# Feed-forward weights multiplied as plain float32 in place of split parts

### What is the reference?

```python
h = x + concat(diff_attention(n), stick_breaking(n)) @ w_out      # n = rms_norm(x); q, k, v = n @ w_in
m = rms_norm(h, norm_ffn_g)
y = h + (silu(m @ w_gate) * (m @ w_up)) @ w_down                  # 1024 -> 2816 -> 1024
y = rms_norm(y, norm_final_g)                                     # all float32; keys and values are outputs too
```

### What does the change do?

The weights go from their places straight to TensorE as float32. The high and low copies of weights, of hg (h times the gain) and of hidden are gone, with the joins. hg is now made by GpSimd, the scaling of the gate by VectorE out of the bank, and a place is free for the next load when TensorE has used it.

```diff
-            def unit_high(i, bank, x, begins, input_made):
-                wait_split(pe, i)
-                w = split(ff_hi, i).rearrange("p (k n) -> p k n", n=P)
-                for e in range(w.shape[1]):
-                    input_made(e)
-                    nc.tensor.matmul(ps[:, bank, 0:2 * TOK], w[:, e], x[:, e], start=(begins and e == 0), stop=False)
-            def unit_low(i, bank, x, ends):
-                w = split(ff_lo, i).rearrange("p (k n) -> p k n", n=P)
-                for e in range(w.shape[1]):
-                    last = nc.tensor.matmul(ps[:, bank, 0:TOK], w[:, e], x[:, e], start=False,
-                                            stop=(ends and e == w.shape[1] - 1))
-                last.then_inc(unit_used, 1)
+            def unit_products(i, bank, x, begins, ends, input_made=None):
+                wait_unit(pe, i)
+                w = unit(i)
+                for e in range(w.shape[1]):
+                    if input_made:
+                        input_made(e)
+                    last = nc.tensor.matmul(ps[:, bank, 0:TOK], w[:, e], x[:, e], start=(begins and e == 0),
+                                            stop=(ends and e == w.shape[1] - 1))
+                last.then_inc(unit_used, 1)
...
-                if before[i] is not None and before[i] >= U_FF:
-                    wait_split(sp, before[i])
-                elif before[i] is not None:
+                if before[i] is not None:
                     sp.wait_ge(unit_used, before[i] + 1)
...
+            for j in range(KD):
+                pool.wait_ge(h_done, j + 1)
+                nc.gpsimd.tensor_scalar(hg[:, j], hT[:, j], t["gain"][:, KD + j:KD + j + 1], None,
+                                        ALU.mult).then_inc(hg_done, 1)
...
-                join(gate_in[:, f % FF_SLOTS], ff_bank(2 * f), gate_summed)
+                nc.vector.tensor_tensor(gate_in[:, f % FF_SLOTS], ps[:, ff_bank(2 * f), 0:TOK], rstd_row[:],
+                                        ALU.mult).then_inc(gate_scaled, 1)
...
+                nc.vector.tensor_tensor(hidden[:, f], ps[:, ff_bank(2 * f + 1), 0:TOK], gated[:, f % FF_SLOTS],
                                         ALU.mult).then_inc(product_done, 1)
...
-                join(yT[:, j], ff_bank(2 * NF + j), y_joined)
-                if j == 0:
-                    dve.wait_ge(row_done, 1)
-                dve.wait_ge(y_joined, j + 1)
-                nc.vector.tensor_tensor(yT[:, j], yT[:, j], rstd_row[:], ALU.mult).then_inc(y_scaled, 1)
+                nc.vector.tensor_tensor(yT[:, j], ps[:, ff_bank(2 * NF + j), 0:TOK], rstd_row[:],
+                                        ALU.mult).then_inc(y_scaled, 1)
```

More of the change, by code:

```diff
@@ L568, in attend_and_feed @@
     EXTRA = 2
-    SPLIT, FF_SLOTS, FF_BANKS = 6, 4, 6
+    FF_SLOTS, FF_BANKS = 4, 6
     SUM_BANKS = (0, 7)
     Y_PARTS = [(a, min(3, KD - a)) for a in range(0, KD, 3)]
-    POOL_EVERY = 3
     K_PLACES = KD * T // UNIT
@@ L615, in attend_and_feed @@
             ring_b = attention_only("ring_b", [P, EXTRA, UNIT])
-        ff_hi, ff_lo = sbuf("ff_hi", [P, SPLIT, UNIT], F32R), sbuf("ff_lo", [P, SPLIT, UNIT], BF16)
-        hg, hg_bf = sbuf("hg", [P, KD, 2 * TOK], F32R), sbuf("hg_bf", [P, KD, TOK], BF16)
+        hg = sbuf("hg", [P, KD, TOK])
         rstd_row = sbuf("rstd_row", [P, TOK])
         hT = sbuf("hT", [P, KD, TOK])
-        gate_in, up_in = sbuf("gate_in", [P, FF_SLOTS, TOK]), sbuf("up_in", [P, FF_SLOTS, TOK])
-        gated, product = sbuf("gated", [P, FF_SLOTS, TOK]), sbuf("product", [P, FF_SLOTS, TOK])
-        hidden, hidden_bf = sbuf("hidden", [P, NF, 2 * TOK], F32R), sbuf("hidden_bf", [P, NF, TOK], BF16)
+        gate_in, gated = sbuf("gate_in", [P, FF_SLOTS, TOK]), sbuf("gated", [P, FF_SLOTS, TOK])
+        hidden = sbuf("hidden", [P, NF, TOK])
         ps = ctx.enter_context(nc.psum_tensor("ps_attend", [P, 8, BANK], F32))
@@ L648, in attend_and_feed @@
         h_done, h_squared, h_summed, h_ms = sem("h_done"), sem("h_squared"), sem("h_summed"), sem("h_ms")
[L649 to L652, removed]
+        h_rstd, hg_done, row_done, gate_scaled = (sem(n) for n in ("h_rstd", "hg_done", "rstd_row_done", "gate_scaled"))
         h_added, h_diagonals, h_spread = sem("h_added"), sem("h_diagonals"), sem("h_spread")
         y_added, y_diagonals, y_spread = sem("y_added"), sem("y_diagonals"), sem("y_spread")
-        gate_done, product_done = sem("gate_done"), sem("product_done")
-        hidden_hi_done, hidden_lo_done, hidden_bf_done = sem("hidden_hi_done"), sem("hidden_lo_done"), sem("hidden_bf_done")
-        y_joined, y_scaled = sem("y_joined"), sem("y_scaled")
+        gate_done, product_done, y_scaled = sem("gate_done"), sem("product_done"), sem("y_scaled")
         y_done, y_squared, y_summed, y_ms, y_rstd, y_gained, y_normed = (
@@ L704, in ff_bank @@
             return 1 + n % FF_BANKS
[L706 to L718, removed]
         def pv_group_freed(G):
@@ L830, in _ @@
             to_rstd(o_stats[0:OWN_S, 1, 1], head_ms, head_rstd, 2)
[L832 to L839, removed]
-            to_rstd(ms[:], h_ms, h_rstd, 2)
[L841 to L856, removed]
+            for j in range(KD):
+                pool.wait_ge(h_done, j + 1)
+                nc.gpsimd.tensor_scalar(hg[:, j], hT[:, j], t["gain"][:, KD + j:KD + j + 1], None,
+                                        ALU.mult).then_inc(hg_done, 1)
+            to_rstd(ms[:], h_ms, h_rstd, 2)
             to_rstd(ms[:], y_ms, y_rstd, 2)
@@ L1001, in _ @@
                     first_stage(head, part)
[L1003 to L1009, removed]
             def gate(f):
@@ L1015, in gate @@
                 nc.scalar.activation(gated[:, f % FF_SLOTS], gate_in[:, f % FF_SLOTS], ACT.Silu).then_inc(gate_done, 1)
-            def hidden_high(f):
-                act.wait_ge(product_done, f + 1)
-                nc.scalar.copy(hidden[:, f, 0:TOK], product[:, f % FF_SLOTS]).then_inc(hidden_hi_done, 1)
             def y_square(j):
@@ L1031, in _ @@
                 act.wait_ge(h_done, j + 1)
-                gain = t["gain"][:, KD + j:KD + j + 1]
-                nc.scalar.activation(hg[:, j, 0:TOK], hT[:, j], ACT.Copy, scale=gain).then_inc(hg_hi_done, 1)
                 nc.scalar.activation(sq[:, j], hT[:, j], ACT.Square).then_inc(h_squared, 1)
-                nc.scalar.activation(hg_bf[:, j], hT[:, j], ACT.Copy, scale=gain).then_inc(hg_bf_done, 1)
-                if 1 <= j <= SPLIT:
-                    high_part(U_FF + j - 1)
             for f in range(NF):
[L1039 to L1049, removed]
-            for j in range(KD):
[L1051 to L1055, removed]
+                gate(f)
+            for j in range(KD):
+                y_square(j)
         @block.vector
@@ L1244, in rstd_diagonals, with gate_scale @@
                                             ALU.mult).then_inc(diagonals_done, 1)
[L1246 to L1263, removed]
+            def gate_scale(f):
                 dve.wait_ge(unit_used, U_FF + 2 * f + 1)
@@ L1266, in gate_join, with multiply @@
                     dve.wait_ge(gate_done, f - FF_SLOTS + 1)
-                join(gate_in[:, f % FF_SLOTS], ff_bank(2 * f), gate_summed)
-            def up_join(f):
+                nc.vector.tensor_tensor(gate_in[:, f % FF_SLOTS], ps[:, ff_bank(2 * f), 0:TOK], rstd_row[:],
+                                        ALU.mult).then_inc(gate_scaled, 1)
+            def multiply(f):
                 dve.wait_ge(unit_used, U_FF + 2 * f + 2)
-                join(up_in[:, f % FF_SLOTS], ff_bank(2 * f + 1), up_summed)
-            def multiply(f):
                 dve.wait_ge(gate_done, f + 1)
[L1275 to L1278, removed]
+                nc.vector.tensor_tensor(hidden[:, f], ps[:, ff_bank(2 * f + 1), 0:TOK], gated[:, f % FF_SLOTS],
                                         ALU.mult).then_inc(product_done, 1)
[L1281 to L1284, removed]
             for j in range(KD):
@@ L1288, in _ @@
                 nc.vector.tensor_tensor(hT[:, j], ps[:, 4 + j % 4, 0:TOK], t["x_mine"][:, j], ALU.add).then_inc(h_done, 1)
-                if j >= 1:
-                    gained_low(j - 1)
                 if j >= 2:
                     add_squares(j - 1, h_squared, h_added)
[L1293 to L1299, removed]
-                low_part(U_FF + 2 * f + SPLIT)
-                if f == 0:
-                    rstd_diagonals(h_rstd, h_diagonals)
-                if f == 1:
-                    dve.wait_ge(h_spread, 1)
-                    nc.vector.tensor_copy(rstd_row[:], ps[:, 0, 8:8 + TOK]).then_inc(row_done, 1)
-                up_join(f)
-                if f < NF - 1:
-                    low_part(U_FF + 2 * f + SPLIT + 1)
-                if f >= 1:
-                    multiply(f - 1)
-                if f >= 2:
-                    hidden_low(f - 2)
+            tokens_ms(h_summed, h_ms)
+            rstd_diagonals(h_rstd, h_diagonals)
+            dve.wait_ge(h_spread, 1)
```

(58 more changed lines are left out.)

### What does the profiler show before the change?

One profiled execution on the slowest core, in us unless ns is written; L12 is line 12 of the kernel. 1 busy time (PEld: TensorE's weight loads), 2 busy tenths in 40 slices (PEclk: granted clock), 3 DMA queues, 4 the chain that ended last, 5 costly groups with the idle time before them and its releaser, 6 DMA issues. The chain is left out here.

```text
span 498.7 us, 7446 instructions; the slowest of 8 cores (495.4 to 498.7 us)
## 1 busy us (share of the span) xinstructions
PE 448.0 (90%) x3007; PEld 389.3 (78%) x3007; DVE 290.9 (58%) x405; ACT 216.2 (43%) x347; POOL 169.2 (34%) x111
## 2 busy tenths in 40 slices
PE   6996999999999999997887687999899977987994
PEld 5996999999888788877542663779899877976993
DVE  2996221722000300029844948992949999998995
ACT  4951011000111411135677562645747555555661
POOL 0565300000000000025084706400337888887440
PEclk8888899999999999998978888999878899798997
DMA  8943101211300230019785969804999998773001
GB/s 193 327 154 127 43 1 42 85 42 43 106 1 0 85 127 1 0 46 305 255 303 196 305 167 319 296 38 120 311 348 340 320 318 276 235 234 118 3 1 45
DMA packets 23586, 78.27 MB, mean 157 GB/s; under 512 B 2816, under 2 KB 4864, under 8 KB 23424
## 3 DMA queue, kind: packets, MB, share of 16 engines
q1 hardware_dynamic: 23104, 76.22, 47.3%
q0 software_dynamic: 448, 1.57, 0.9%
HBM read 75.66 MB, written 2.13 MB: 156 GB/s over the span
## 5 line engine op out<-in xcount | busy, mean ns | idle before, releaser
L418 PE MATMUL ps_kv<-xg_hi,w_hi 128*128 128x364 f32 (+1 forms) x192 | 67.0, 349 | 7.9 <-DVE kT L343 3.8
L1521 PE MATMUL ps_attend<-hg,ff_hi 128*128 128x272 f32 x352 | 60.6, 318 | 9.4 <-POOL ff_lo L835 7.3
L419 PE MATMUL ps_kv<-xg_lo,w_hi 128*128 128x364 f32 (+1 forms) x192 | 65.9, 343 | 0.0
L1521 PEld LDWEIGHTS ps_attend<-hg,ff_hi 128*128 128x128 f32 x352 | 51.4, 209 | 10.7 <-issue 8.1
L827 POOL TENSOR_TENSOR k_parts<-kT,k_parts 64x1024 fp32r<-64x1024 f32 x16 | 46.4, 2900 | 33.5 <-ACT k_parts L937 31.6
L494 PE MATMUL ps_kv<-w_lo,xg_hi 128*128 128x512 f32 (+1 forms) x144 | 56.1, 390 | 0.0
L493 PE MATMUL ps_kv<-w_hi,xg_hi 128*128 128x512 f32 (+1 forms) x144 | 56.1, 389 | 0.0
L495 PE MATMUL ps_kv<-w_hi,xg_lo 128*128 128x512 f32 (+1 forms) x144 | 56.0, 389 | 0.0
L309 DVE TENSOR_TENSOR w_lo<-ring_a,w_hi 128x1024 fp32r<-128x1024 f32 (+1 forms) x16 | 21.3, 1339 | 47.0 <-ACT w_hi L236 46.8
L260 ACT ACTIVATE v<-ps_kv,rstd_col 128x512 f32<-128x512 f32 (+1 forms) x18 | 12.5, 692 | 79.7 <-PE ps_kv L495 79.7
L418 PEld LDWEIGHTS ps_kv<-xg_hi,w_hi 128*128 128x128 f32 x192 | 38.8, 202 | 9.6 <-DVE w_lo L309 4.1
(11 more groups left out here) (187 smaller groups left out, 911.6 us busy)
## 6 DMA issues: line engine op xcount, KB each, us to landing
kT<-in_w_gu SPq DMA_DIRECT2D x18, 512.0 KB, 16.1
v<-in_w_gu SPq DMA_DIRECT2D x18, 512.0 KB, 13.6
ring_a<-in_w_kv SPq DMA_DIRECT2D x14, 512.0 KB, 3.8
ring_a<-in_k_cache SPq DMA_DIRECT2D x11, 512.0 KB, 6.2
ring_a<-in_v_cache SPq DMA_DIRECT2D x8, 512.0 KB, 9.0
ring_a<-in_w_gu SPq DMA_DIRECT2D x8, 512.0 KB, 12.2
v<-in_x_t SPq DMA_DIRECT2D x7, 544.0 KB, 10.6
kT<-in_w_down SPq DMA_DIRECT2D x7, 512.0 KB, 5.5
```

The costliest lines, as they stand in the source:

```text
L418: nc.tensor.matmul(out, w[0], xg_hi[:, k, a:a + n], start=(k == 0), stop=False)
L419: nc.tensor.matmul(out, w[0], xg_lo[:, k, a:a + n], start=False, stop=False)
L1521: nc.tensor.matmul(ps[:, bank, 0:2 * TOK], w[:, e], x[:, e], start=(begins and e == 0), stop=False)
```

### How fast was the old version?

| | before |
|---|---|
| time, median of 3 | 504.54 us (502.85 to 505.17) |
| the profiled execution | 500.47 us, its longest core's span 498.7 us |
| busy TensorE (matmul) / VectorE | 448.0 us (90%) / 290.9 us (58%) |
| busy ScalarE / GpSimd | 216.2 us (43%) / 169.2 us (34%) |
| read from HBM | 75.66 MB |
| granted TensorE clock, mean of the eight cores | 0.922 to 0.940 |

### Faster or slower?

Slower: a run takes 2.1% more time than it did.

| | before | after |
|---|---|---|
| time, median | 504.13 us of 4 (502.85 to 505.17) | 514.79 us of 4 (514.27 to 515.29) |
| ratio, 95% interval | | 1.0207 (1.0164 to 1.0251) |
| the profiled execution, its longest span | 500.47 us, 498.7 us | 514.27 us, 512.5 us |
| busy TensorE / VectorE | 448.0 / 290.9 us | 475.3 / 174.4 us |
| busy ScalarE / GpSimd | 216.2 / 169.2 us | 142.4 / 80.0 us |

The account below looks back on a forecast made before the run. TensorE, VectorE and weight loads were taken as near their limit in the feed-forward part. TensorE's 137 us plus 2.5 us make 139.5 us against 131.2 us, less 0.4 us: about 7 us slower, 511 us (500 to 519).

Parts of the forecast that it names:

- The direction: Whole kernel: predicted slower by about 7 us, with chances of slower 0.74, within half a per cent 0.10, faster 0.16.
- the price of a product: Feed-forward part: each of 528 float32 products takes TensorE 0.235 us at full clock, 0.277 us at the lower one.
- the assumed mix of clocks: Feed-forward part: products at full and lower clock mixed, 0.26 us each, 137 us, between 124 and 146 us.
- its reason, the loads: Feed-forward part: clock 0.81 while TensorE and loads are both busy, 1.00 after; loads last about two thirds of it.
- The engines that were freed: Feed-forward part: splits, joins and bfloat16 copies leave VectorE, ScalarE and GpSimd, so VectorE no longer holds TensorE back.
- the weights' arrival near its limit: Feed-forward part before the change: weight loads, at 220 GB/s, called near their limit together with TensorE and VectorE.
- The start and the tail: Ends of the feed-forward part: perhaps 1.5 us less wait for hg, at most about 0.4 us (one join) less tail.
- the start and the small products of the norm's sums: Feed-forward part: about 2.5 us for the shortened start and the sums, added to the products, giving 139.5 us.
- The way to the other side: Feed-forward part: other engines nearly idle, clock 1.00 throughout; 124 + 2.5 us replace 131.2 us, kernel about 499 us; faster 0.16.

### Why was the prediction right, which term was too small and which reason failed?

The forecast was 511 us (500 to 519), slower; the measured time is 514.79 us, 10.7 us more than before where 7 were forecast. The direction and the price of a product were worked out and held. That the assumed mix of clocks came out near was in part luck: its reason, the loads, failed, and on another chip the same kernel ran at the full clock once.

**The main cause.** The change turned the feed-forward part from a stretch paced in large part by VectorE, with gaps on TensorE, into one that TensorE alone paces without a gap. Each of its 528 float32 products is two records on TensorE. At the granted clock of 0.81 a record came every 139.5 ns, 0.279 us a product, and the part went from 128.6 to 131.2 us (0.25 us a product, waiting included) to 139.4 to 143.8 us on the four cores that were compared. At a clock of 1.00 on all cores the same kernel had a record every 115.8 ns, the part took 123.6 us and the kernel 492.58 us, on a chip where the kernel before takes 504.14 us; in its five other runs there, with one or two pairs of cores at a lower clock, it took 515.89 to 519.96 us. So the product's price together with the clock makes the loss; at the full clock the change is a gain. From these rows the part breaks even with the 130 us of before at an estimated mean clock of 123.6 / 130 = 0.95; core 5 had 0.83 until 475 us and 0.93 after, core 0 had 0.87.

**The engines that were freed.** The forecast was that VectorE would no longer hold TensorE back. That is right: TensorE was busy 116.7 of 130 us in the part of core 5 before, and 117.0 of 117.0 us of the stretch 358 to 475 us after. With the split matmuls of before, but nothing split, the part took 109.7 us at a clock of 1.00 and 119.0 us at 0.81, against 129.7 us on a core of before with a mean of 0.89: VectorE had held it back by 10 to 20 us. The forecast also called the weights' arrival near its limit; its row has them at 220 GB/s and a DMA share of 0.69, and the changed kernel's reached 345 GB/s at 1.01. The start and the tail were forecast to give 1.5 and 0.4 us: the wait of 1.9 us for the feed-forward input is gone, and from the last feed-forward product to the end of the span it is 8.5 us in place of 9.2 us on core 5.

**The price of a product.** It was read from the out projection as 0.235 us at the full clock and 0.277 at the lower one; measured were 0.232 and 0.279. The page "FP8 and Floating Point Precision" of the Trainium skill, section "TensorE Precision Notes", says that a true float32 product makes four passes through the array; by that, an estimate for 136 columns at 2.4 GHz is 4 x 136 / 2.4 = 227 ns, and the trace, with 232 ns, agrees within 3%. The columns are not the only limit: with 68 of the 136 columns the distance of records fell from 115.8 to 111.7 ns alone, which leaves the weight loads to hold it (argued, not shown apart). The page "TensorE: Matmul & The Clock Gate" of the Trainium skill, section "LDWEIGHTS (loading the stationary operand)", gives columns / 1.2 ns for a load, 107 ns for 128 columns; the 111.7 ns agree within 5%.

**The term that was mis-sized.** The forecast took a mix of both clocks, 0.26 us a product and 137 us for all, 139.5 us with the start and the small products of the norm's sums. Measured in the same way, cores 0 and 2 agree with 139.4 and 140.1 us, and cores 5 and 7 are over it with 143.2 and 143.8 us. On core 5 the clock was 0.81 from 370 to 470 us, as long as the loads ran, about three quarters of the part where two thirds were assumed; and after the loads it was 0.90 to 0.96, where 1.00 was expected. That the part would begin later, by 0.3 to 4.7 us, was no term of the sum. The sum itself gives 139.5 - 131.2 - 0.4 = 7.9 us, and not the 7 that went into the forecast.

**The reason that failed.** The forecast put the lower clock down to the loads beside TensorE. With loads at 0.99 of the DMA time, all eight cores ran at 1.00 in one run of the unchanged new kernel (492.58 us); with the later loads left out, on another chip, four cores stood at 0.81 through the part and the kernel took 517.97 us. In the kernel before, too, the clock was 1.00 from 395 to 410 us with the loads at a share of 1.00, and 0.83 from 455 to 465 us with them at 0.04; the forecast went by two other stretches. A zero input did no better than real data (492.44 us against 492.58 us with all cores alike). What grants the clock stays open: chips differ, runs on one chip differ, and pairs of cores differ within a run.

**The way to the other side.** It was named as 499 us with the clock at 1.00 throughout. That case exists, once in six runs on another chip: 492.58 us, 11.6 us less than before where about 5 were forecast. Its given reason, that the other engines are idle, was not shown, as the same kernel with the same idle engines also took 516 to 520 us there.

**Why the kernel before minds the clock less.** On one chip a pair of cores at a mean clock of 0.89 to 0.90 took 502.9 us where the others took 493.8 to 500.2 us; with the change a pair at 0.91 took 514 us where the others took 485 to 491 us. Two things contribute to it. Where TensorE waits for VectorE, a slower clock only fills the waits, as cores 1 and 5 of the kernel before show with VectorE busy for 20.00 and 19.40 of 20 us (TensorE, clock, DMA share, GB/s):

```profile
435.00:455.00 20.00, 13.63 (x132) 1.00 0.66 218
435.00:455.00 20.00, 16.92 (x136) 0.84 0.74 217
```

At 0.84 TensorE was busy for 3.3 us more and did no fewer products. And the split products lose less themselves: with nothing split, so that TensorE waits for nobody, a pair went from 0.190 us at 1.00 to 0.216 us at 0.81, where the plain product goes from 0.232 to 0.279 us. How much of the difference each of the two makes was not measured apart. With the change every product pays for the clock, and the slowest pair of cores sets the time of all eight.

### What carries over to other kernels?

Work taken off a busy VectorE is worth what the stage's next limit leaves; price that limit at the clock which its own dense stretches are granted, and on the slowest cores, before calling it a gain. Plain float32 saves all splitting, but at 136 columns a product costs TensorE 0.232 us at the full clock where the split pair costs 0.190 us, and with half the columns its records came hardly faster (111.7 ns in place of 115.8). Where a result hangs on the clock, run the unchanged kernel beside the experiment on the same chip: without that control, the zero input would have looked like the explanation here.

### What did the runs show of the hardware that was not expected?

- The granted clock of 0.81 is held steadily between the two levels of 1.2 and 2.4 GHz, and is no mean over stretches at either: 144 records lasted 309 to 315 ns, at even distances of 139.5 to 140 ns, and 139.5 / 115.8 = 1.20 is near 1 / 0.81. The remark ahead of the prediction that values between 0.5 and 1 are means over both levels does not hold for it.
- The Trainium skill tells of such a state, on its page "TensorE: Matmul & The Clock Gate", section "Seeing it yourself": a peak-current limiter sets a whole die to 13/16 (0.8125) of the clock once three of its cores run dense matmuls, and operands of zero do not trip it.
- The kernel before took 504 us on two chips of the experiments and 524 us on a third, which granted 0.85 between 100 and 200 us where the other two granted 1.00.
